# SSD chunks without the mask product: a rectified difference of sums, one exponential for four heads, and a masked product of B and C

## The diff under test

The mask leaves TensorE's sum in chunks 1 to 9 (chunk 0 keeps its own mask). ScalarE now takes relu(own sum - sum) for each head, which is zero where the difference has the wrong sign, and then one exponential of the negated result for all four heads; it waits for the four before that one. Where the mask was false the decay is then 1 and no longer 0, so VectorE first multiplies the product of B and C (116x116) with a triangle of ones, `upto`, into the new tile `cbm`, waits for it, and uses `cbm` in place of the product in PSUM. The table holds the sums themselves in place of the negated ones, and the building of the tile `cut` on GpSimd is gone.

```diff
@@ PE, s1
-                    lb = L if c else NS
-                    ctm = (cut if c else cut_s)[:, 0:lb].unsqueeze(1).to_broadcast([P, HG, lb])
-                    pe.matmul(bc_bank[0:lb, 0:HG * lb], identr[:, 0:lb], ctm, start=True, stop=False)
                     if c:
                         if c == 1:
                             pe.wait_ge(ar_lo, g + 1)
                         mm = pe.matmul(bc_bank[0:L, 0:HG * L], pick[:, c - 1:c].to_broadcast([P, L]),
-                                       acs_r[:, 0:HG * L], start=False, stop=True)
+                                       acs_r[:, 0:HG * L], start=True, stop=True)
                     else:
+                        pe.matmul(bc_bank[0:NS, 0:HG * NS], identr[:, 0:NS], cut_s[:].unsqueeze(1).to_broadcast([P, HG, NS]),
+                                  start=True, stop=False)
@@ ACT, dt_tables
-                act.activation(tabs[0:L, NACS, 1:CH, :], bank[3][0:L, NH:V].rearrange("p (c h) -> p c h", h=NH), ACT.Copy, scale=-1.0)
+                act.activation(tabs[0:L, ACS, 1:CH, :], bank[3][0:L, NH:V].rearrange("p (c h) -> p c h", h=NH), ACT.Copy)
@@ ACT, group
-                act.activation(tab[0:L, EACS, :, :], tab[0:L, NACS, :, :], ACT.Exp, scale=-1.0)
+                act.activation(tab[0:L, EACS, :, :], tab[0:L, ACS, :, :], ACT.Exp)
@@ ACT, chunk_a
                 for q in range(HG):
-                    a = act.activation(dec[0:l, q * l:(q + 1) * l], bc_bank[0:l, q * lb:q * lb + l], ACT.Exp,
-                                       bias=tab[0:l, NACS, c, q:q + 1])
-                a.then_inc(e_done, 1)
+                    a = act.activation(dec[0:l, q * l:(q + 1) * l], bc_bank[0:l, q * lb:q * lb + l], ACT.Relu,
+                                       bias=tab[0:l, ACS, c, q:q + 1], scale=-1.0)
+                a.then_inc(e_gap, 1)
+                act.wait_ge(e_gap, n + 1)
+                act.activation(dec[0:l, 0:HG * l], dec[0:l, 0:HG * l], ACT.Exp, scale=-1.0).then_inc(e_done, 1)
@@ DVE, take_tables
-                    dve.tensor_tensor(tab[0:L, DEND, :, :], tab[0:L, TOT, :, :], tab[0:L, NACS, :, :], ALU.add)\
+                    dve.tensor_tensor(tab[0:L, DEND, :, :], tab[0:L, TOT, :, :], tab[0:L, ACS, :, :], ALU.subtract)\
@@ DVE, chunk_in
+                cb = t_bank[0:l, 384:384 + l]
+                if c:
+                    dve.tensor_tensor(cbm[0:l, 0:l], cb, upto[0:l, 0:l], ALU.mult).then_inc(cb_cut, 1)
+                    dve.wait_ge(cb_cut, NCH * g + c)
+                    cb = cbm[0:l, 0:l]
                 dve.wait_ge(e_done, n + 1)
                 dve.tensor_tensor(wts[0:l, 0:HG * l].rearrange("p (q e) -> p q e", q=HG),
                                   dec[0:l, 0:HG * l].rearrange("p (q e) -> p q e", q=HG),
-                                  t_bank[0:l, 384:384 + l].unsqueeze(1).to_broadcast([l, HG, l]), ALU.mult)\
+                                  cb.unsqueeze(1).to_broadcast([l, HG, l]), ALU.mult)\
                    .then_inc(w_ready, 1)
```

More of the change, by code:

```diff
@@ L148, in hybrid_step @@
         of_seq = sb("of_seq", [NS, DB])
-        cut = sb("cut", [P, L], F32R)
+        cbm = sb("cbm", [P, L])
         cut_s = sb("cut_s", [P, NS], F32R)
@@ L238, in hybrid_step @@
         V = CH * NH
-        DT, DTA, NACS, TOT, EACS, DEND = range(6)
+        DT, DTA, ACS, TOT, EACS, DEND = range(6)
         tab = carve(6 * CH * HG).rearrange("p (a c h) -> p a c h", a=6, c=CH)
@@ L317, in hybrid_step @@
         dt_kept, dt_turned = sem("dt_kept"), sem("dt_turned")
-        tc_step, ar_blank = sem("tc_step"), sem("ar_blank")
+        tc_step, ar_blank, e_gap, cb_cut = sem("tc_step"), sem("ar_blank"), sem("e_gap"), sem("cb_cut")
         wd_hi, tabx_ready, z_mul = sem("wd_hi"), sem("tabx_ready"), sem("z_mul")
@@ L1431, in dt_tables @@
                 act.wait_ge(dt_acs, 1)
-                act.activation(tabs[0:L, NACS, 1:CH, :], bank[3][0:L, NH:V].rearrange("p (c h) -> p c h", h=NH), ACT.Copy, scale=-1.0)
-                act.activation(tabs[0:NS, NACS, 0, :], bank[3][0:NS, 0:NH], ACT.Copy, scale=-1.0)
+                act.activation(tabs[0:L, ACS, 1:CH, :], bank[3][0:L, NH:V].rearrange("p (c h) -> p c h", h=NH), ACT.Copy)
+                act.activation(tabs[0:NS, ACS, 0, :], bank[3][0:NS, 0:NH], ACT.Copy)
                 act.activation(tabs[:, TOT, 1:CH, :], bank[4][:, NH:V].rearrange("p (c h) -> p c h", h=NH), ACT.Copy, scale=float(D))
@@ L2086, in _ @@
             step(pool.affine_select(out=upto[:], in_=upto[:], compare_op=ALU.is_ge, fill=0.0, base=0,
-                                    pattern=[[1, L]], channel_multiplier=-1))
-            step(pool.memset(cut[:].bitcast(F32), 0.0))
-            step(pool.affine_select(out=cut[:], in_=cut[:].bitcast(F32), compare_op=ALU.is_ge, fill=NEG, base=0,
                                     pattern=[[1, L]], channel_multiplier=-1))
```

## The computation

```python
acs = jnp.cumsum(dt * A, axis=2)
diff = acs[:, :, :, None] - acs[:, :, None, :]
causal = jnp.tril(jnp.ones((chunk, chunk), dtype=bool))[:, :, None, None]
decay = jnp.exp(jnp.where(causal, diff, -jnp.inf))
cb = jnp.einsum('bclgn,bcsgn->bclsg', Cm, Bm)
w = cb[..., None] * decay * dt[:, :, None]
y_diag = jnp.einsum('bclsgr,bcsgrp->bclgrp', w, x)
```

## Where the time went without the edit

| | |
|---|---|
| median of 3 runs | 3286.77 us (3284.39 to 3288.01) |
| profiled execution: time, span | 3285.82 us, 3283.8 us |
| mean granted clock of TensorE, as a share of full speed | 0.991 |
| TensorE busy | 3194.1 us, 97% of the span |
| VectorE busy | 1516.9 us, 46% |
| ScalarE busy | 896.3 us, 27% |
| ScalarE line 1539, the exponentials | 86.3 us, 320 times, 351 ns |
| ScalarE line 1387 (128x368) | 511 ns each |
| ScalarE line 1190 (128x1024) | 1050 ns each |
| two VectorE gate operations (line 2044, 128x116), at 1921.66 us | 0.58 us |
| ScalarE table loads at line 1539 | 10, of 1283 ns each |

### Its profile

One profiled execution on the slowest core, in us unless ns is written; L12 is line 12 of the kernel. 1 busy time (PEld: TensorE's weight loads), 2 busy tenths in 40 slices (PEclk: granted clock), 3 DMA queues, 4 the chain that ended last, 5 costly groups with the idle time before them and its releaser, 6 DMA issues.

```text
span 3283.8 us, 48826 instructions
## 1 busy us (share of the span) xinstructions
PE 3194.1 (97%) x19000; PEld 3054.0 (93%) x19000; DVE 1516.9 (46%) x2665; ACT 896.3 (27%) x1533; POOL 1006.4 (31%) x867
## 2 busy tenths in 40 slices
PE   7999999999999998999999999999979999999998
PEld 6994999999999997899999999999969999999997
DVE  3007353223332339576685756758574322223324
ACT  4126231111111113443433324333332111111112
POOL 5114352223222224333233232322343222223220
PEclk9999999999999999999999999999989999999999
DMA  4110111111111111111211111111101111111111
GB/s 123 39 38 18 33 46 39 45 45 45 40 43 45 45 43 34 34 54 41 66 35 46 54 41 54 34 59 35 46 28 46 45 45 45 38 45 45 45 45 55
DMA packets 224646, 147.64 MB, mean 45 GB/s; under 512 B 6658, under 2 KB 206434, under 8 KB 224480
## 3 DMA queue, kind: packets, MB, share of 16 engines
q1 hardware_dynamic: 224344, 145.90, 15.1%
q10 hardware_dynamic: 176, 0.02, 0.0%
HBM read 131.18 MB, written 15.44 MB: 45 GB/s over the span
## 4 chain that ended last, share of the span: by engine, by line
PE 85%; DVE 6%; issue 4%; POOL 3%; ACT 1%; POOLq 0%; DVEq 0%; ACTq 0%
PE bank L623 74%; PE bank L614 3%; PE bank L1035 2%; DVE arena L1676 1%; PE bank L1040 1%; PE bank L1041 1%; POOL arena L2281 1%; PE bank L772 1%; POOL wlo L2111 1%; PE bank L782 1%; PE bank L783 1%; DVE arena L1701 1%; DVE arena L1703 1%; PE bank L1152 0%; PE bank L1006 0%
## 5 line engine op out<-in xcount | busy, mean ns | idle before, releaser
L623 PE MATMUL bank<-xhi,whi 128*128 128x368 f32 x3840 | 1283.4, 334 | 19.4 <-POOL xlo L2132 5.3
L623 PE MATMUL bank<-xlo,whi 128*128 128x368 f32 x3840 | 1271.5, 331 | 0.0
L623 PE MATMUL bank<-xhi,wlo 128*128 128x368 f32 x3840 | 1268.4, 330 | 0.0
L2111 POOL TENSOR_TENSOR wlo<-stage,whi 128x1024 fp32r<-128x1024 f32 x192 | 466.7, 2431 | 1438.2 <-ACT whi L1190 1438.2
L623 PEld LDWEIGHTS bank<-xhi,whi 128*128 128x128 f32 x3840 | 724.5, 189 | 33.4 <-issue 18.0
L623 PEld LDWEIGHTS bank<-xlo,whi 128*128 128x128 f32 x3840 | 723.5, 188 | 3.5 <-issue 0.3
L623 PEld LDWEIGHTS bank<-xhi,wlo 128*128 128x128 f32 x3840 | 723.8, 188 | 0.0
L623 PE MATMUL bank<-ahi,whi 128*128 128x368 f32 x1440 | 493.3, 343 | 10.8 <-DVE h L1965 6.6
L623 PE MATMUL bank<-alo,whi 128*128 128x368 f32 x1440 | 477.7, 332 | 0.0
L623 PE MATMUL bank<-ahi,wlo 128*128 128x368 f32 x1440 | 477.6, 332 | 0.0
L1190 ACT ACTIVATE whi<-stage 128x1024 fp32r<-128x1024 f32 x220 | 231.0, 1050 | 636.7 <-PE bank L623 633.6
(11 more groups left out here) (224 smaller groups left out, 2975.9 us busy)
## 6 DMA issues: line engine op xcount, KB each, us to landing
stage<-in_ssd_w_in SPq DMA_DIRECT2D x48, 512.0 KB, 4.1
stage<-in_ffn_w_gate SPq DMA_DIRECT2D x44, 512.0 KB, 3.8
stage<-in_ffn_w_up SPq DMA_DIRECT2D x44, 512.0 KB, 3.8
stage<-in_ffn_w_down SPq DMA_DIRECT2D x44, 512.0 KB, 3.7
stage<-in_cf_w_pw SPq DMA_DIRECT2D x24, 512.0 KB, 4.1
arena<-in_state_ssm SPq DMA_DIRECT2D x16, 512.0 KB, 4.8
out_ss_s<-arena SPq DMA_DIRECT2D x16, 512.0 KB, 3.3
stage<-in_ssd_w_out SPq DMA_DIRECT2D x16, 512.0 KB, 5.1
```

The source lines that it names most:

```text
L623: mm = pe.matmul(bank[b][:, 0:TC], w[:, slot, w0:w0 + P], x[:, k, cs], start=n == 0, stop=n == 3 * len(offs) - 1)
L2111: pool.tensor_tensor(wlo[:, slot, :], stage[:, slot, :], whi[:, slot, :].bitcast(F32), ALU.subtract)\
```

## Measured

Slower: a run takes 1.6% more time than it did.

| | before | after |
|---|---|---|
| median | 3287.39 us (3284.39 to 3291.68) | 3338.36 us (3336.95 to 3339.13) |
| ratio, 95% interval | | 1.0155 (1.014 to 1.017) |
| span of the profiled execution | 3283.8 us | 3336.6 us |
| matrix products of TensorE | 19000 | 18928 |

What follows compares the result with a forecast made beforehand. TensorE was taken as the bound where the chunks are. Chunk terms of -2.0 - 3.4 + 2.2 = -3 us and +6 us at group starts summed to +3 us: 3290 us forecast, between 3279 and 3300.

Steps and rivals of the forecast that it cites:

- The weights keep their duration, and VectorE's chain grows by the extra product alone, 0.28 us: In a steady chunk VectorE gets one more product of 116 columns and waits for it, about 0.28 us.
- The table either is reloaded by the rectification or is not, and probably is not: On ScalarE, rectifying might reload the table, 1.28 us each time, making the kernel far slower; given little chance.
- A later start of each group costs what its chain gets longer, 0.7 us: At each group's start, added exponential, wait and VectorE product, less 0.25 us, delay by 0.7 us: +6 us over eight groups.
- The exponential: At each group's start, a further ScalarE exponential over 464 columns, 0.6 us, comes into the chain.
- Steady chunks give back only a little of the matrix product, since VectorE's chain has little slack: Of 72 x 0.21 = 15 us that TensorE could give back, not all is gain; the chunks sum to -3 us.
- a chunk with two output passes: In five chunks per group, of 0.21 us some 0.05 us stays as gain: -2.0 us over eight groups.
- one with three: Two chunks per group have one more output pass and keep all 0.21 us: -3.4 us over eight groups.
- chunk 8 to 9: Chunk 8, behind which no further chunk is prepared, loses 0.28 us: +2.2 us over eight groups.
- the price of a signal: In steady chunks, 0.1 us for the signal after VectorE's sums; with it the next transposes wait about 0.16 us.
- Nearly all of TensorE's idle time with a releaser, where the chunks are, is short waits for the end of `chunk_y`: From 1344 to 2390 us, nearly all TensorE idle time with a releaser is transposes waiting shortly for VectorE's line 2035.

## Afterwards

### Why the prediction was wrong

The main cause is that the new tile for the masked product lies in SBUF, so that VectorE's weights have two SBUF operands and wait for GpSimd's running operation; the second is that ScalarE's table load moved into the chain at each group's start; and where both act TensorE's clock falls there, in all eight groups. With one of the two undone, either one, it falls in two groups, with both undone in one, and in none before. With both undone and all else of the change kept, the kernel takes 3289.64 us, 4.5 us above the kernel before; with them it stands 51.0 us above.

The prices can be read from the distance between the first state additions (each group's first sum of the scaled state and a chunk's part) of two neighbouring groups, among groups 1 to 7 and, but for the change itself, where the clock did not fall. It is 140.33 us before, 140.13 with both causes undone, 143.1 with the operand in SBUF alone, and 141.4 with the late table load alone. After the change it is 146.77. So per group the operand costs 2.97 us and the load 1.27. These two make 144.37, and the falling clock is the 2.4 left to 146.77. Taken eight times, as an estimate that counts the first group like the others, that is 24, 10 and 19 us; the rest of the change gives 0.2 us per group back (2 us), and the sum is 51 us.

Point by point:

- *The weights keep their duration, and VectorE's chain grows by the extra product alone, 0.28 us.* This is the step that failed most. The product took 0.27 us, but the weights rose from 0.63 to 0.97 us in nearly every chunk, and to 1.62 us in the chunk where GpSimd splits a weight tile. The prediction took VectorE by itself. The timeline before has GpSimd's scaling of x 0.16 us after the start of VectorE's weights (1915.09 us):

```profile
1915.25 0.61 POOL L2321 TENSOR_TENSOR arena<-arena 116x256 f32<-116x256 f32 x1 [3.24 <-DVE arena L2008]
```

The extra product moves the weights behind the start of this operation, and the prediction did not ask what changing the memory of an operand does between the two engines. With the product written back to PSUM the weights took 0.64 us, even beside a 2.41 us operation of GpSimd, and the kernel took 3307.17 us instead of 3338.36. With both operands in SBUF, but GpSimd's scaling of x held back until the weights were done, they took 0.64 us too outside that one chunk of a group, and the kernel took 3316.89 us.

- The Trainium skill has this rule on the page "SBUF — State Buffer", section "Who interferes with whom": a VectorE instruction with two SBUF inputs contends with a GpSimd instruction that reads SBUF, one with at most one SBUF input outside the two-port modes does not, and the contention is an exclusive lock on ports that the two engines share. The waits agree: the weights end 0.50 us after GpSimd's operation, whether that had 0.47 or 1.12 us left to run, and take 0.64 us where GpSimd waits or where one operand is in PSUM. The ports themselves no run here shows.
- *The table either is reloaded by the rectification or is not, and probably is not.* The number of loads indeed stayed at 10. What counts is where the load stands: it comes with the first function that needs its table. Before, this was the function that the chunk began with, and the load of 1.28 us ran while ScalarE waited for TensorE. Rectifying needs no load, so the load came behind it, in front of the exponential that everybody waits for. One element of exponential ahead of the wait brought the kernel from 3338.36 to 3312.72 us.
- The Trainium skill, "ScalarE: Activation LUTs", section "Table sets: the hidden batching unit", says that cheap functions such as relu are in every set beside one expensive one. The trace agrees: no load stands at the rectifications, and all ten stand at the exponential.
- *A later start of each group costs what its chain gets longer, 0.7 us.* The exponential was sized well (0.59 us, forecast 0.6), but the chain from ScalarE's start to the transposes became 2.43 us longer, 1.28 of them the load. And the wait had a second price that was not in the sum: TensorE fell to half clock behind it, in all eight groups, at about 2.4 us each (2.8 us for the one fall that could be read by itself, in the kernel with the product in PSUM). With the operand and the load put back and the clock full, a group's start (from the last state addition of one group to the first of the next) took 0.46 us more than before, less than the forecast.
- *Steady chunks give back only a little of the matrix product, since VectorE's chain has little slack.* This was right. With both causes undone a chunk with two output passes takes 4.74 us instead of 4.84 (forecast: 0.05 us less), one with three 5.65 instead of 5.87 (0.21 less), and chunk 8 to 9 takes 4.69 instead of 4.38 (0.28 more). That a chunk with two output passes gave back 0.10 us and not 0.05 fits the price of a signal, which the prediction put at 0.1 us: the transposes load 0.05 us after VectorE's end (1958.99 to 1959.04). So of the 15 us that 72 products of 0.21 us make, the change without its two causes gives back less than 2 us in groups 1 to 7.
- *Nearly all of TensorE's idle time with a releaser, where the chunks are, is short waits for the end of `chunk_y`.* This was too strong: they are 7.1 us of 15.5, and the largest other wait stands at 2389 us, where the chunks end. No term of the sum hangs on it.

```profile
PE bank L1152 <- POOL arena L2312: 5.7, 1, 5.7
```

- The 4.5 us that remain with both causes undone lie in the first group, where the clock fell to 0.51 there too: from its first state addition to that of the second group 130.73 us pass instead of 127.82, and about as much is lost ahead of the first, while the other groups give 0.2 us each back. Here the longer chain is enough for a fall; why the first group is more sensitive was not tried. Nor was it tried what part of a fall each single wait has: with the product in PSUM and the late load, groups with the same waits kept the clock or lost it.

### What to carry to other kernels

When a change moves an operand of a VectorE operation from PSUM to SBUF and the other operand lies in SBUF already, look at what GpSimd runs at the same moment, because the price here was the rest of that operation's time and not more columns on VectorE. When it puts a cheap function in front of one that needs a table, look at where the load then stands, not at how many there are; a one-element use of the function ahead of the wait keeps it in idle time. And a wait of TensorE has a second price where the clock falls behind it, so that two small delays in the same place can cost more together than their sum (6.6 us per group here, where the two alone make 4.2).

### What the runs showed of the hardware

- A VectorE product of two SBUF operands (116x464) takes 0.64 us undisturbed, as with one operand in PSUM (0.637); issued while GpSimd works on SBUF it ends 0.50 us after GpSimd does (0.97 and 1.62 us), in all 72 prompt chunks within 0.03 us, and the GpSimd operation behind it is stretched from 0.61 to 1.01 us. With one operand in PSUM it ended 0.47 us ahead of a GpSimd operation that had been running when it was issued.
- At the edge, TensorE's clock is not decided by the length of single waits: in one run of the kernel with the product in PSUM, group starts whose waits had the same lengths (1.2, 0.8 and 0.3 us) went on at a granted clock of 1.00 or fell to 0.50, and the fall that could be read cost 2.8 us.
